# GpSimd joins the third and fourth quarter of the outputs' columns with x, in VectorE's place

### What does this kernel compute?

```python
def first_block(x, ...):
    ...
        x = x + rms_norm(merged @ w_out[l], norm_post_w[l])
    return x

def second_block(x, ...):
    for l in range(DEPTH_2):          # 2 layers
        h = rms_norm_2(x, norm_w[l])
        p = h @ w_in[l]
        ...
        x = x + y @ w_out[l]
    return x
```

### What was edited?

GpSimd joins quarters 2 and 3, each half of the tokens in two instructions: the product in place in `k.weighed`, then the sum into x. It begins once VectorE has joined quarters 0 and 1 (`joined` at 6). VectorE joins only these two. `joined` now counts to 14, and the waits of TensorE, ScalarE and the transfer queue are set to the new counts; the clearing of `padded_b` on GpSimd comes behind its joins.

```diff
@@ sync
         if layer == 0:
-            sp.wait_ge(s.joined, since.joined + 10)
+            sp.wait_ge(s.joined, since.joined + 14)
             for m in range(2):
                 sp.dma_start(t["state"][:, m], x_in[:, m]).then_inc(k.kept, 16)
@@ scalar
             else:
-                act.wait_ge(s.joined, since.joined + 10)
+                act.wait_ge(s.joined, since.joined + 14)
                 x, total = x_in[:, m], k.squares[:, m, 0:1]
@@ vector
                 if c == 0:
                     k.weigh_last()
                     dve.wait_ge(k.first.ow, 8)
-                if c < 3:
-                    join(c + 1)
+                if c == 0:
+                    join(1)
                 split_x(c)
@@ tensor
         def turn_x(j):
             if layer == 0:
-                pe.wait_ge(s.joined, since.joined + (2 * (j // 4) + 4 if j >= 2 else 2))
+                pe.wait_ge(s.joined, since.joined + (2, 4, 6, 10, 14)[j // 4 + (j >= 2)])
@@ gpsimd
         else:
             pool.wait_ge(k.first.oroot, 1)
             pool.wait_ge(k.first.ow, 8)
+            pool.wait_ge(k.first.xt_in, 16)
+            pool.wait_ge(s.joined, since.joined + 6)
+            for c in (2, 3):
+                for m in range(2):
+                    at = since.joined + 6 + 4 * (c - 2) + 2 * m
+                    there, part = x_in[:, m, cols(c)], k.weighed[:, c, m]
+                    pool.tensor_scalar(part, part, k.post_root[:, m:m + 1], None, ALU.mult).then_inc(s.joined, 1)
+                    pool.wait_ge(s.joined, at + 1)
+                    pool.tensor_tensor(there, part, there, ALU.add).then_inc(s.joined, 1)
         pool.memset(padded_b[:], 0.0).then_inc(s.cleared, 1)
```

More of the change, by code:

```diff
@@ L1335 @@
     "kended0": 6, "byrounded": 4, "kended1": 6, "acopied0": 1, "xtdone0": 7, "acopied1": 1, "xtdone1": 7, "ucopy0": 2,
-    "osq": 12, "orstd": 8, "ucopy1": 2, "orounded": 3, "joined": 10, "xsplit": 19, "averaged": 1, "split": 68, "rowed": 1,
+    "osq": 12, "orstd": 8, "ucopy1": 2, "orounded": 3, "joined": 14, "xsplit": 19, "averaged": 1, "split": 68, "rowed": 1,
     "gscaled": 8, "opened": 4, "xscaled": 4, "normed": 4, "taps": 124, "kroped": 4, "keyed": 8, "roped": 12, "split12": 1,
```

### What did one profiled run look like?

The page is one execution under the profiler, slowest core; times in us unless marked ns, Lnnn a source line. Parts: engine busy times, 40 slices in busy tenths (PEclk is TensorE's granted clock), DMA queues, the critical chain, the costliest instruction groups (busy, mean ns, idle before and its releaser), DMA issues.

```text
span 1922.1 us, 32121 instructions
## 1 busy us (share of the span) xinstructions
PE 1903.7 (99%) x13772; PEld 1717.1 (89%) x13772; DVE 1265.9 (66%) x1775; ACT 1103.9 (57%) x1506; POOL 70.6 (4%) x66
## 2 busy tenths in 40 slices
PE   9999999999999999999999999999999999999998
PEld 8999989999888888888899999998889999999887
DVE  7778765555544444655699888754648988876453
ACT  7787755454533333434645688926455577893541
POOL 0111100000000000000000000100000000010000
PEclk9999999999999999999999999999999999999999
DMA  7555454444455555465564434322666444432163
GB/s 265 181 186 184 158 192 165 154 154 155 171 189 190 194 197 200 177 261 194 188 225 161 172 138 152 132 71 97 225 222 222 176 155 154 153 127 94 67 228 122
DMA packets 52270, 328.96 MB, mean 171 GB/s; under 512 B 7968, under 2 KB 9888, under 8 KB 14368
## 3 DMA queue, kind: packets, MB, share of 16 engines
q1 hardware_dynamic: 52128, 326.90, 47.4%
HBM read 320.59 MB, written 6.29 MB: 170 GB/s over the span
## 4 chain that ended last, share of the span: by engine, by line
PE 96%; ACT 1%; DVE 1%; issue 0%; DMA 0%; SPq 0%; DVEq 0%; ACTq 0%
PE z L309 44%; PE z L321 38%; PE aux L1119 1%; PE aux L2742 1%; PE z L345 1%; PE z L333 1%; PE aux L1167 1%; PE aux L2644 1%; PE aux L1184 1%; PE aux L2747 1%; PE aux L2606 1%; PE z L2631 1%; PE aux L2826 0%; DMA x_first<-in_x_dram 0%; PE z L2635 0%
## 5 line engine op out<-in xcount | busy, mean ns | idle before, releaser
L282 DVE TENSOR_TENSOR w_lo<-w_raw,w_hi 128x2048 fp32r<-128x2048 f32 x274 | 631.7, 2307 | 368.7 <-ACT w_hi L274 368.1
L274 ACT ACTIVATE w_hi<-w_raw 128x2048 fp32r<-128x2048 f32 x286 | 546.5, 1915 | 418.9 <-DMA w_raw<-in_w_dram 418.9
L309 PE MATMUL z<-xn_hi,w_hi 128*128 128x256 f32 x2112 | 618.7, 293 | 0.0
L309 PE MATMUL z<-xn_lo,w_hi 128*128 128x256 f32 x2112 | 597.1, 283 | 0.0
L309 PE MATMUL z<-xn_hi,w_lo 128*128 128x256 f32 x2112 | 597.1, 283 | 0.0
L309 PEld LDWEIGHTS z<-xn_hi,w_hi 128*128 128x128 f32 x2112 | 404.1, 191 | 15.8 <-issue 11.8
L309 PEld LDWEIGHTS z<-xn_lo,w_hi 128*128 128x128 f32 x2112 | 404.6, 192 | 5.0 <-issue 4.3
L309 PEld LDWEIGHTS z<-xn_hi,w_lo 128*128 128x128 f32 x2112 | 404.3, 191 | 0.0
L321 PE MATMUL z<-w_hi,xn_hi 128*128 128x512 f32 x568 | 222.9, 393 | 0.0
L321 PE MATMUL z<-w_hi,xn_lo 128*128 128x512 f32 x568 | 221.1, 389 | 0.0
L321 PE MATMUL z<-w_lo,xn_hi 128*128 128x512 f32 x568 | 221.0, 389 | 0.0
(11 more groups left out here) (431 smaller groups left out, 2501.4 us busy)
## 6 DMA issues: line engine op xcount, KB each, us to landing
w_raw<-in_w_dram SPq DMA_DIRECT2D x287, 1024.0 KB, 4.8
gate_w<-in_lru_w_dram SPq DMA_DIRECT2D x8, 512.0 KB, 3.5
x_t<-state_dram SPq DMA_DIRECT2D x2, 2048.0 KB, 9.2
x_first<-in_x_dram SPq DMA_DIRECT2D x4, 512.0 KB, 6.5
x_t<-in_x_dram SPq DMA_DIRECT2D x1, 2048.0 KB, 12.6
state_dram<-x_t SPq DMA_DIRECT2D x2, 1024.0 KB, 4.9
pw<-in_pw_dram SPq DMA_DIRECT2D x2, 1024.0 KB, 6.0
state_dram<-x_t SPq DMA_DIRECT2D x8, 256.0 KB, 6.1
```

The lines of the kernel that those rows point to most:

```text
L274: act.activation(self.k.w_hi[:, self.place(n)], self.k.w_raw[:, self.place(n)], ACT.Copy).then_inc(self.s.rounded, 1)
L282: dve.tensor_tensor(self.k.w_lo[:, at], self.k.w_raw[:, at], self.k.w_hi[:, at].bitcast(F32), ALU.subtract)\
L309: ins = pe.matmul(out, w[:, kk], x[:, kk], start=kk == 0 and j == 0, stop=kk == KT - 1 and j == 2)
```

### What were the times without the change?

| | us |
|---|---|
| median of 3 runs | 1924.19 |
| profiled execution, its own time | 1923.92 |
| its span in the profile | 1922.1 |
| TensorE busy | 1903.7 (99%) |
| VectorE busy | 1265.9 (66%) |
| ScalarE busy | 1103.9 (57%) |
| GpSimd busy | 70.6 (4%) |

### What happened to the run time?

Run time stayed within half a per cent, up by 0.34%.

| | before | after |
|---|---|---|
| median of 6 runs each, us | 1924.08 | 1930.89 |
| lowest to highest, us | 1923.83 to 1925.27 | 1929.99 to 1931.34 |
| profiled execution / its span, us | 1923.92 / 1922.1 | 1930.38 / 1928.6 |
| TensorE busy, us | 1903.7 | 1905.3 |
| GpSimd busy, us | 70.6 | 82.3 |

The kernel became 6.8 us slower: ratio 1.0034, 95% interval 1.0021 to 1.0047. It lies 0.4 us above the forecast range.

What follows compares the result with a forecast made beforehand. The prediction took TensorE to bound the kernel, with the change acting in the seam between the blocks. It added a 2.2 us wait to 1924.2 for 1926.4 us, 8 in 10 between 1924.0 and 1930.5.

Steps and rivals of the forecast that it cites:

- Taking the joins off VectorE wins at most 0.19 us: Seam between blocks: removing two 1.4 us VectorE joins could save only TensorE's 0.19 us wait ahead of tile 12.
- The wait passes to the end: After tile 12: TensorE takes its work in order, so nothing later returns its idle time of some 2.2 us.
- The product at 0.8 us: GpSimd's joins: product estimated from the 1.30 us sum at 0.7 to 1.3 us, 0.8 likeliest, without a row.
- the 2.2 forecast: Turn of tile 12: fourth quarter ready at 946.1 against 943.87, so TensorE idles some 2.2 us.
- The third quarter, which the prediction had ready just in time: Turn of tile 8: third quarter ready from GpSimd at 941.3 us, just at the turn.
- A little contention: GpSimd's joins: each half takes 2.4 us rather than 2.2, as its half-sized subtractions cost more than half of 1.30.
- The clock: TensorE behind its idle stretch: clock might be lowered again, one of two alternatives for some 1930 us; no separate chance.
- a case of some 1930 us: Seam: 1.3 us product with more contention (3 us a half, fourth quarter at 948.5), or lower TensorE clock; no separate chance.
- Its case without a loss: Seam: product takes 0.5 us, fourth quarter ready about 943.9, 0.19 us wait gone, time 1924.0 us; no separate chance.

### Why the prediction missed by size, not by mechanism

**The main cause.** The prediction was 1926.4 us: TensorE waits 2.2 us for the fourth quarter of x. The change makes the kernel 6.8 us slower, because the fourth quarter comes so late from GpSimd that TensorE's turn of its first tile (tile 12) stands 5.1 us later in the seam. GpSimd needs 12.1 us for what VectorE had done in 2.8 us between its other work. With the four products left out the kernel took 1924.08 us, and with only the fourth quarter on GpSimd 1924.34 us, beside 1924.09 for the kernel before: once the chain on GpSimd is short enough for the turn of tile 12, nothing is lost. Another 1.0 us is the lower clock of TensorE behind its idle stretch.

**Taking the joins off VectorE wins at most 0.19 us: not contradicted.** VectorE's two joins stood in gaps that TensorE, running its rows at the lower clock, and ScalarE's copies set. None of the runs was measurably faster than the kernel before. But in each of them GpSimd's work held up VectorE's, so that none shows the gain by itself.

**The wait passes to the end: right.** TensorE takes its work in order and is 99% busy behind the seam. In the profiles 6.12 of the 6.5 us of longer span arise between the last product of the first block and the spread of the roots.

**The product at 0.8 us: the step that failed.** It was estimated from the sum, as one that reads a tensor less. It took 1.69 us on average against 1.27 for the sum, and still 1.62 us with a constant factor. So a half (the join of 128 tokens with one quarter) took 3.03 us, not 2.4; four halves took 12.1 us instead of 9.6, and these 2.5 us are most of the 2.9 by which the lateness of 5.1 us exceeds the 2.2 forecast. The rest is mostly the 0.19 us from VectorE's last join to GpSimd's first product and the 0.13 us from its last sum to the turn. The third quarter, which the prediction had ready just in time, came late too: TensorE waited 1.40 us for it. The estimate had no row of this operation on this engine behind it, and its upper bound of 1.3 us, the sum's own time, was taken for safe. The Trainium skill, GPSIMD Engine Reference, section 3.1, calls VectorE the rule for elementwise work and gives an addition of 2048 elements 4497 ns on GpSimd against 2293 ns on VectorE. The sum here, 1.27 us for 512 elements, agrees roughly with a quarter of that (an estimate from the page of 1.12 us) and a fixed part.

**A little contention: right, at about half its size.** The prediction allowed 0.2 us a half, 0.8 us in all, for GpSimd being held up. GpSimd's sums stayed at 1.27 us. Its product took 1.58 us the first time and 1.72 us the other three, when a held-up VectorE subtraction was still ending; that is some 0.4 us in all (an estimate from the difference). VectorE was held up more, its subtractions 1.3 to 1.4 us beside a sum instead of 0.42; but those had slack: from 937.3 us on, TensorE's two waits up to tile 12 were both for GpSimd. With GpSimd's full load on a scratch tile and the joins left on VectorE the kernel took 1925.52 us, 1.4 us more than before with an interval that just takes in no change. So contention can probably cost here, but it isn't the main part of this loss.

**The clock: named as a risk, left out of the sum.** TensorE idled 3.64 us ahead of tile 12, and its granted clock was 0.50, the lower of its two levels (1.2 GHz), behind that; the stretch to the spread of the roots grew by 1.01 us. With 24 matrix products that nobody reads put into TensorE's wait the clock stayed at 1.00, the stretch fell from 11.30 to 10.09 us and the time to 1929.10 us. The prediction named the slow product or the lower clock as a case of some 1930 us, as alternatives. By its own sum, three us a half alone give a lateness of 4.6 us (948.5 against 943.87 us) and 1928.8 us; some 1930 us takes both. Both came, one out of the other, and the time ended at 1930.89, just over the upper bound of 1930.5. The prediction gave 0.23 to a time slower by over 0.2%, and 0.34% came. (Its case without a loss, the product at 0.5 us, also adds up otherwise than stated: four halves of 1.9 us from 936.5 end at 944.1 us, not 943.9.) About 5.1 us of lateness and 1.0 to 1.2 of clock are shown; some 0.5 to 0.7 us of the 6.8 aren't assigned.

### What carries over to other kernels?

Work moved to an idle engine has to be priced there as a chain with a deadline: count its instructions end to end from the moment that the first may start, and compare that with the moment at which the waiting engine asks. What one engine does in one instruction (0.74 us for a half on VectorE) was two on the other (3.03 us on GpSimd), and an operation without a row on that engine should be given a range that reaches well above its nearest neighbour. A wait that the critical engine did not have before can cost twice, once in itself and once in the clock behind it, as it did here.

### What did the runs show of the hardware?

A product of a 128x512 f32 tile with a scalar took GpSimd 1.62 us with a constant and 1.69 us with a factor for each token (means of four; 1.58 us where it was held up least), longer than the sum of two such tiles (1.27 us).

GpSimd and VectorE held each other up, by the kind of operation. A VectorE subtraction of two SBUF tiles beside a GpSimd sum lasted until about 0.3 us behind the sum's end (1.41 and 1.27 us instead of 0.42). An instruction with an operand from PSUM took its usual 0.48 us beside a sum. Beside a GpSimd product it mattered when the subtraction began: the four of the change that began 0.8 us or more behind the product's start took their usual 0.42 to 0.43 us, but one that began 0.3 us behind it took twice that:

```profile
L2009 DVE TENSOR_TENSOR raw_lo<-x_whole,raw_hi x1: 840/840/840, 946.4 to 946.4; 128x256 fp32r<-128x256 f32 x1
```

The other way round, with GpSimd on the fourth quarter only, a product issued while VectorE joined took 2.26 us instead of 1.58. The kernel before has the same twelve times: GpSimd's 128x256 subtraction L2932 began while VectorE subtracted two SBUF tiles (L282), and each time it ended 0.6 us behind VectorE, however long that still took (1.3 to 1.7 us). The first of them:

```profile
1111.60 2.28 DVE L282 TENSOR_TENSOR w_lo<-w_raw,w_hi 128x2048 fp32r<-128x2048 f32 x1
...
1112.27 2.20 POOL L2932 TENSOR_TENSOR y_lo<-y_now,y_hi 128x256 fp32r<-128x256 f32 x1 [16.17 <-ACT y_hi L1765]
```

The Trainium skill, SBUF — State Buffer, section "SBUF: two separate sides", has the two engines share a pair of ports as an exclusive lock for the whole instruction, against a VectorE operation with two SBUF inputs. The long subtractions agree (1.41 us), and so does GpSimd's wait for VectorE (2.20 us); the subtractions of 0.43 us in the middle of products don't, although a product reads SBUF too. There the measurement decides.
